# A one-layer streaming encoder on eight cores: gelu and the gating product ahead of the next feed-forward column, and the last prefix block ahead of the first squares

### Which function is being tuned?

```python
def conv_ffn(h, buf, w_ffn_up, w_dw, b_dw, w_ffn_down):
    L = h.shape[1]
    up = h @ w_ffn_up
    a, g = jnp.split(up, 2, axis=-1)                       # 2 x 2816 columns
    ext = jnp.concatenate([buf.astype(a.dtype), a], axis=1)
    conv = ext[:, 0:L] * w_dw[0]
    for k in range(1, CONV_W):                             # CONV_W = 3
        conv = conv + ext[:, k:k + L] * w_dw[k]
    conv = conv + b_dw
    act = jax.nn.gelu(conv) * g
    return act @ w_ffn_down, ext[:, -(CONV_W - 1):]

def layer(x, ...):
    h = rmsnorm(x, p['g_pre1'])
    z = h @ p['w_in']                                      # state space, pooling, attention
    ...
    x = x + rmsnorm(merged @ p['w_out'], p['g_post1'])
    h2 = rmsnorm(x, p['g_pre2'])
    f, conv_new = conv_ffn(h2, conv_buf, p['w_ffn_up'], p['w_dw'], p['b_dw'], p['w_ffn_down'])
    x = x + rmsnorm(f, p['g_post2'])
```

### Which lines change?

In ScalarE's program the gelu of column jq - 1 is moved from behind the copies of column jq to ahead of them, and VectorE's gating product of column jq - 1 from behind the convolution of column jq to ahead of it. At the start, ScalarE evicts the last prefix block before the squares of the first tile, not after them. No instruction is added or removed.

```diff
@@ def ffn(t): of ScalarE
             for jq in range(NFF):
                 u = NFF * j + jq
+                if jq:
+                    gelu(t, jq - 1)
                 ap, fr = full_wait(ac, ("a", j, jq))
...
                 for sg in t["segs"]:
                     hf, c = divmod(sg["c0"] + sg["n"] - HC, hn)
                     ac.copy(out=ahist[:, jq, sg["sid"], :], in_=ap[:, hf, c:c + HC]).then_inc(fr, 1)
-                if jq:
-                    gelu(t, jq - 1)
             gelu(t, NFF - 1)
@@ ScalarE, after the prefix blocks
         m0 = mains[0]
+        prefix_rows(NPB - 1)
         full_wait(ac, ("w", 0, 7))
         ac.wait_ge(s_x[0], x_count(0))
         for i in range(2):
             h4 = slice(i * 4 * m0["n"], (i + 1) * 4 * m0["n"])
             ac.activation(out=isq[:, h4], in_=x0F[:, h4], func=AF.Square).then_inc(s_isq, 1)
-        prefix_rows(NPB - 1)
         ac.wait_ge(s_tabs, 1)
@@ def ffn(t): of VectorE
                 wd = [prm[:, P_WDW + jq * 3 + k:P_WDW + jq * 3 + k + 1] for k in range(3)]
+                if jq:
+                    gate(jq - 1)
                 freed(v, ("a", j, jq))
                 m = mark(v.scalar_tensor_tensor(out=cb[:, HC:W], in0=ab[:, HC - 1:W - 1], scalar=wd[1], in1=cb[:, HC:W],
                                                 op0=ALU.mult, op1=ALU.add))
...
                 if jq == 0 and j + 1 < NM:
                     yp_out(mains[j + 1])
-                if jq:
-                    gate(jq - 1)
             gate(NFF - 1)
```

### Where does the old version spend its time?

How to read it: one execution, slowest core, us unless ns; L and a number is a source line. 1 busy time by engine, 2 the same in 40 slices (tenths; PEclk the granted TensorE clock), 3 DMA queues, 4 the chain that set the end, 5 groups by cost and what they waited for, 6 DMA issues and landing times.

```text
span 1487.1 us, 29304 instructions; the slowest of 8 cores (1468.6 to 1487.1 us)
## 1 busy us (share of the span) xinstructions
PE 1248.1 (84%) x10368; PEld 963.8 (65%) x10368; DVE 753.8 (51%) x1530; ACT 625.9 (42%) x1327; POOL 371.6 (25%) x472
## 2 busy tenths in 40 slices
PE   2999968868896999899869987997788889959992
PEld 0566645646683778678647875785577777827782
DVE  6765685485244553723555548335445472245513
ACT  3633423232353554434525442354467333345431
POOL 0658550273232000124400002244000031430003
PEclk9978877879896999989979998998899998969996
DMA  9795976669998997453313233523132244313341
GB/s 194 120 128 75 129 107 152 97 116 174 158 182 161 179 188 157 153 202 107 115 57 138 92 107 136 199 100 113 58 129 101 99 156 130 106 52 129 120 136 62
DMA packets 39774, 190.12 MB, mean 128 GB/s; under 512 B 9040, under 2 KB 9936, under 8 KB 25936
## 3 DMA queue, kind: packets, MB, share of 16 engines
q1 hardware_dynamic: 25984, 143.68, 30.2%
q0 software_dynamic: 13648, 44.57, 23.3%
HBM read 223.56 MB, written 39.65 MB: 177 GB/s over the span
## 4 chain that ended last, share of the span: by engine, by line
PE 59%; DVE 15%; issue 10%; ACT 7%; POOL 4%; DMA 3%; DVEq 0%; ACTq 0%; POOLq 0%; SPq 0%
PE ps L548 43%; PE ps L593 2%; ACT s_arena L1369 2%; PE ps L615 2%; DVE s_arena L1995 2%; DVE s_arena L1987 2%; PE ps L868 2%; DVE s_arena L1865 2%; POOL s_arena L2182 2%; DMA s_arena<-wsrc 2%; PE ps L639 1%; PE ps L640 1%; PE ps L866 1%; DMA s_wA<-wbf 1%; PE ps L562 1%
## 5 line engine op out<-in xcount | busy, mean ns | idle before, releaser
L548 PE MATMUL ps<-s_arena,s_wA 128*128 128x260 bf16 (+1 forms) x6784 | 844.7, 283 | 109.6 <-DVE s_arena L1987 42.7
L548 PEld LDWEIGHTS ps<-s_arena,s_wA 128*128 128x128 bf16 x6784 | 665.7, 100 | 263.6 <-issue 145.3
L2182 POOL TENSOR_TENSOR s_arena<-s_arena 128x520 f32<-128x520 f32 (+1 forms) x64 | 103.1, 1641 | 651.7 <-DVE s_arena L1902 651.7
L1911 DVE SCALAR_TENSOR_TENSOR s_arena<-s_arena,ps 128x520 f32<-128x520 f32 (+1 forms) x96 | 66.8, 697 | 183.1 <-ACT s_arena L1235 87.5
L1995 DVE SCALAR_TENSOR_TENSOR s_arena<-s_arena,s_prm 128x520 f32<-128x520 f32 (+1 forms) x88 | 67.2, 764 | 182.0 <-ACT s_ahist L1374 182.0
L1235 ACT ACTIVATE s_arena<-ps,s_hbias 128x520 f32<-128x520 f32 (+1 forms) x96 | 66.6, 696 | 168.5 <-PE ps L548 168.5
L1902 DVE SCALAR_TENSOR_TENSOR s_arena<-s_arena,s_prm,s_rstd 128x520 f32<-128x520 f32 (+1 forms) x64 | 81.5, 1320 | 98.9 <-ACT s_rstd L1103 98.4
L1357 ACT COPY s_arena<-s_ahist 128x2 f32<-128x2 f32 x132 | 21.0, 191 | 211.7 <-PE ps L548 210.3
L1080 ACT ACTIVATE s_sq<-s_arena 128x520 bf16<-128x520 f32 (+1 forms) x120 | 74.4, 634 | 19.6 <-POOL s_arena L2182 9.9
L1369 ACT ACTIVATE s_arena<-ps,s_prm 128x520 f32<-128x520 f32 (+1 forms) x132 | 81.2, 658 | 0.0
L593 PE MATMUL ps<-s_arena,s_wA 128*128 128x512 bf16 x192 | 53.5, 434 | 29.0 <-ACT s_arena L1413 28.9
(11 more groups left out here) (240 smaller groups left out, 1593.5 us busy)
## 6 DMA issues: line engine op xcount, KB each, us to landing
s_wA<-wbf SPq DMA_DIRECT2D x84, 1024.0 KB, 5.5
s_wA<-wbf SPq DMA_DIRECT2D x32, 704.0 KB, 4.9
wbf<-wsrc POOLq DMA_DIRECT2D x21, 1024.0 KB, 25.5
s_wA<-xpre POOLq DMA_DIRECT2D x12, 1024.0 KB, 11.2
s_wB<-wbf SPq DMA_DIRECT2D x20, 512.0 KB, 7.1
s_arena<-xT SPq DMA_DIRECT2D x3, 2080.0 KB, 11.5
yT<-s_arena SPq DMA_DIRECT2D x3, 2080.0 KB, 6.5
wbf<-wsrc POOLq DMA_DIRECT2D x8, 704.0 KB, 31.2
```

The costliest lines, as they stand in the source:

```text
L548: ins = pe.matmul(ap[:, hf, 0:hn], lh, rh[:, hf * hn:(hf + 1) * hn], start=kc == 0, stop=kc == kcn - 1)
L1911: v.scalar_tensor_tensor(out=halves(dst, t), in0=halves(gate[:, ot % 4, :], t), scalar=1.0, in1=ap[:, :, 0:hn], op0=ALU.add, op1=ALU.mult) ...
L2182: po_.tensor_tensor(out=x[:, ot, 0:n], in0=x[:, ot, 0:n], in1=tf[:, u % 3, 0:n], op=ALU.add).then_inc(s_x2, 1)
```

### How fast was the old version?

| | |
|---|---|
| time, median of 3 | 1479.55 us |
| the profiled execution: its time, span of the slowest core | 1488.67 us, 1487.1 us |
| spans of the 8 cores | 1468.6 to 1487.1 us |
| busy: PE, DVE, ACT, POOL | 84%, 51%, 42%, 25% |
| L548 on PE (most matmuls): count, busy | 6784, 844.7 us |
| PE waits for DVE L1987 (gating product) | 42.7 us, 43 times |
| PE waits for ACT L1127 (eviction of a prefix block) before L674 (block sums) | 7.2 us, once |
| copies, scale and bias, ahead of the convolution: ACT L1357, L1364, L1369 | 21.0, 55.5, 81.2 us busy |
| convolution, DVE L1995 and L1998 | 67.2 us and 67.2 us busy |
| gelu, ACT L1337 | 58.5 us busy |

### What was expected?

ScalarE's serial copies-convolution-gelu loop was to replace TensorE as pace setter. Prefix -3.6, tiles 1 and 3 -3.3, tile 0 +0.6 and tile 2 +11.6 sum to +5.3 us: 1484.9 us, range 1479 to 1490.

### What happened to the run time?

The kernel now needs 1.3% less time.

The changed kernel takes 1461.33 us (median of 4 runs, 1457.87 to 1465.81) against 1480.59 us (4 runs) on the same chip: ratio 0.9871, 95% interval 0.9836 to 0.9906. That is 19.1 us faster (0.0129 x 1480.59). Forecast was 1484.9 us, slower. Medians here are over all runs, ratios over the undisturbed ones.

What follows compares the result with a forecast made beforehand.

Steps and rivals of the forecast that it cites:

- this wait (42.7 us in all) should vanish: Feed-forward columns: TensorE's wait for the slot freed by the gating product, 42.7 us in all, should disappear.
- The loops: Feed-forward: copies, convolution and gelu become serial; tiles 1 and 3 gain 3.3 us together, tile 0 loses 0.6, tile 2 11.6.
- The tail: End of each tile's feed-forward, last column: claimed to stay as it is, with no term in the sum.
- The prefix: Near 250 us: TensorE and VectorE's block sums start about 3.6 us earlier, as ScalarE's prefix eviction precedes its 3.76-us squares.
- strongest way to the other side: Tile 2's feed-forward: loop hides its latency, columns stay at 4.39 us, total 1473.3 us; any faster result had chance 0.13.

### Why was the prediction wrong?

The forecast was 1484.9 us, slower by 5.3; the change made the kernel faster by 19.1 us (ratio 0.9871, interval 0.9836 to 0.9906).

**The main cause: a stall at the start of the feed-forward of tiles 0, 1 and 2 that the forecast did not see.** Before the change the gating product of column 0 stood behind the convolution of column 1 on VectorE. TensorE had by then used each of its four PSUM slots, since two pooling groups of the next tile stand between the first columns. It waited 4.2, 4.1 and 5.0 us for that product, and its granted clock read 0.50 behind the wait, the level of 1.2 GHz: in tile 2 the next 64 matmuls took 9.83 us instead of 7.36. From the copies of column 0 to those of column 2 it took 15.4, 14.6 and 15.8 us on one core; with the new order in the second column alone 9.5, 9.7 and 10.1 us, 16.5 us less in sum. That kernel gained 16.6 us as a whole (ratio 0.9888, interval 0.9842 to 0.9934, which is 9.8 to 23.5 us). Three early products are the larger part of the 19.1 us. In tile 2 TensorE was busy for 0.31 of 5 us, and then ran 5 us at a granted clock of 0.50, where after the change it read 1.00. The Trainium skill, "TensorE: Matmul & The Clock Gate", Part 1 ("The HAM clock gate"), says that an array that has been idle is clocked at 1.2 GHz instead of 2.4, and the trace agrees: the clock is at the lower level behind the wait of 5.0 us.

The step that failed is the price of TensorE's waits for the slot that the gating product frees. The forecast says "this wait (42.7 us in all) should vanish", and counts for it only what the period of a column changes: 0.08 us a column in tiles 1 and 3, from a wait of 0.48 us in each pair. It took the period from the middle of the tiles and applied it to all 21 steps. But 13.3 of the 42.7 us were three waits of 4 to 5 us with a fall of the clock behind each, and their term in the sum, some 16.5 us, was left at nothing. Nor did the rest vanish: 22.1 us of these waits are left after the change, 19.7 of them in tile 2. The waits of the kernel before give a longest one of 5.0 us, ten times the 0.48 us, and the measured 88.8 us of tile 1 do not fit 21 columns of 3.895 us (81.8 us). Either number would have led to the stall.

**The loops were right.** The forecast was that copies, convolution and gelu of a column become one serial loop on ScalarE and VectorE, and that it sets the pace. Forecast were 3.82 us a column in tiles 1 and 3, 4.03 in tile 0 and 4.94 in tile 2; the trace shows 3.82, 4.03 and 4.87. Forecast for the four tiles was a loss of 8.9 us; with the new order in all columns but the second the four feed-forwards were 8.9 us longer (370.9 against 362.0 us). By tile that is +0.8, -1.1, +10.6 and -1.4 us, where the forecast had +0.6, -1.65, +11.6 and -1.65, so the signs hold and the equal sums are in part chance.

**The tail was wrong.** "The last column's tail stays as it is" held for the copies, convolution, gelu and product, but not for TensorE. When ScalarE's loop sets the pace, TensorE is ahead of it and has most of the first down group done. From the last scaled copy to the first eviction of the down projection it took 10.5, 10.5, 10.3 and 6.05 us before and 7.4, 7.6, 6.5 and 4.8 after: 11.0 us less. The time from the first to the last eviction of the four down projections stayed (191.5 us before, 191.7 after), so this gain is not lost again there. This repays the longer loop: with the new order everywhere but in the second column the kernel took 1485.98 us, ratio 1.001 (0.9976 to 1.0044), where the forecast's sum of loops alone would have given some 9 us more. In tile 2 itself the loss stays larger than the tail's gain (103.5 against 99.3 us for the feed-forward even without the stall, 93.6 with the second column alone changed).

**The prefix was right for the wait and too small for the stage.** Moving the last prefix eviction ahead of the squares was to bring 3.6 us, read from one core. TensorE's wait for that eviction fell from between 5.0 and 8.4 us on the 8 cores (7.1 on average) to 3.5 us on all, so by 3.6 on average, though by 1.5 to 4.9 on single cores: the squares ahead of it also waited 0.3 to 3.8 us for the rows of the first tile. With this move alone the kernel took 1478.04 us, ratio 0.9943 (0.9911 to 0.9975), and the first feed-forward started about 6 us earlier. Where the 2 us or so beyond the wait come from stays open; they arose behind the start of the block sums.

The account: 5.3 us forecast, less 16.5 (start), 11.0 (tails) and about 2.4 (prefix, 6 instead of 3.6), is -24.6 us. The interval for the measured gain reaches from 13.9 to 24.3 us, so the terms taken from single traces lie just past its end. The three kernels that each made one part of the change give, by their times, 16.6 us less (second column), 1.5 more (all other columns) and 8.5 less (prefix), 23.6 less in sum, which is inside it. That the parts add up without loss is not shown: granted clock and stage lengths differ by some us between executions, and the runs do not resolve what each stage gave back.

The forecast's strongest way to the other side, that columns of tile 2 stay at 4.39 us, did not happen: they took 4.87. That the kernel still came out faster has another cause, the stall.

### What carries over to other kernels?

A period read in the middle of a loop must be multiplied out and held against the stage's own length; where they differ, look at the first and last iterations before anything else, and look at the longest wait beside the sum. Work of a next stage that is put between the first iterations takes slots of a rotating buffer, so there a consumer that runs one iteration late can hold up the producer by a whole chain. When another engine becomes the pace setter, the producer's head start comes back at the stage's end: add that to the sum.

### What did the runs show that was not expected?

- Each wait of 4 to 5 us of TensorE cost its own length and 1.5 to 2.9 us more: the 64 matmuls behind it took 10.19, 8.82 and 9.83 us in tiles 0, 1 and 2, against 7.31 or 7.36. Filling 3.76 us of it with matmuls without use kept the granted clock at 1.00 behind it in tile 2, but the whole did not get faster measurably (0.9996, 0.9961 to 1.0031).
- The transfer of the first tile's rows ended between 0.3 and 3.8 us after ScalarE was ready for it, on the 8 cores of one execution, and TensorE's wait behind it ran from 5.0 to 8.4 us. One core's wait says little about another's.
